# Every other expert load issued through ScalarE's DMA queue

## The edit

The helper that issues an expert load now takes the engine as an argument. SyncE issues the first twelve loads as before, and of the rest those with an even number. ScalarE issues the odd ones inside its expert loop, without a wait of their own: two behind its copies of `raw`, which wait for the fourth chunk of the expert, and one behind its copies to `ysb`, which wait for the sixth. ScalarE's last turn of four experts is written out behind the loop, so that loads beyond the last are left out.

```diff
+    def load_expert(eng, n, it=None):
+        ...
+        eng.dma_start(expert_slot(p), src.rearrange("p a f -> p (a f)")).then_inc(slot_in[SLOT_AT[p]], 16)
...
         with sp.Fori(0, turns) as it:
-            for n in range(AHEAD, AHEAD + BODY):
+            for n in range(AHEAD, AHEAD + BODY, 2):
                 sp.wait_ge(chunk_done, it * BODY + (last_in_slot(n) + 1))
-                load_expert(n, it)
-        for n in range(AHEAD + turns * BODY, NE * PER_E):
+                load_expert(sp, n, it)
+        for n in range(AHEAD + turns * BODY, NE * PER_E, 2):
             sp.wait_ge(chunk_done, last_in_slot(n) + 1)
-            load_expert(n)
-            if n == NE * PER_E - 3:
+            load_expert(sp, n)
+            if n == NE * PER_E - 4:
...
-            with act.Fori(0, NE // UNROLL) as it:
+            def load_odd(it, final, first, behind):
+
+                for q in range(first + 1 - first % 2, behind, 2):
+                    if not final:
+                        load_expert(act, AHEAD + q, it)
+                    elif AHEAD + q + it * BODY < NE * PER_E:
+                        load_expert(act, AHEAD + q + it * BODY)
+
+            def turn(it, final):
                 for i, (u, r) in enumerate(body):
...
                     for j, b in ((0, gate_bank), (1, up_bank)):
                         nc.scalar.activation(raw[:, j, :], b, ACT.Copy).then_inc(raw_ready, 1)
+                    if r == rounds - 1:
+                        load_odd(it, final, u * PER_E, u * PER_E + 4)
                     act.wait_ge(g_ready, n + 1)
                     nc.scalar.activation(sg, gt, ACT.Sigmoid, scale=ALPHA).then_inc(sig_ready, 1)
...
                     for c, lanes in halves:
                         nc.scalar.activation(ysb[halves[i % 2][1], c * 512:c * 512 + 512], out_bank[lanes, :],
                                              ACT.Copy).then_inc(y_ready, 1)
+                    if r == rounds - 1:
+                        load_odd(it, final, u * PER_E + 4, u * PER_E + 6)
+
+            with act.Fori(0, NE // UNROLL - 1) as it:
+                turn(it, False)
+            turn(NE // UNROLL - 1, True)
```

More of the change, by code:

```diff
@@ L406, in in_pairs @@
         return slice(2 * P * (k // 2) + k % 2, 2 * P * (k // 2 + 1), 2)
+    def load_expert(eng, n, it=None):
+        e, k = n // PER_E, n % PER_E
+        p = n % BODY
+        ee = e if it is None else it * UNROLL + e
+        if k < 4:
+            src = w_gu_v[:, bass.ds(ee, 1), k, :]
+        else:
+            src = w_dn_v[:, bass.ds(ee, 1), k - 4, :]
+        eng.dma_start(expert_slot(p), src.rearrange("p a f -> p (a f)")).then_inc(slot_in[SLOT_AT[p]], 16)
     block = ctx.enter_context(nc.Block())
@@ L450, in _ @@
                 sp.dma_start(wkvb, w_kv_b[0].rearrange("p (h n) -> p h n", h=HEADS)).then_inc(kv_here, 16)
[L452 to L461, removed]
         def last_in_slot(n):
```

## What the kernel has to compute

```python
x = x + token_mixer(rms_norm(x, g_attn_norm), ...)
h = rms_norm(x, g_ffn_norm)
# moe_ffn(h): top 4 of 32 experts; for each expert's rows xb:
gu = xb @ w_gu + b_gu                      # w_gu[e]: 1024 x 2048
gate = minimum(gu[..., :1024], 7.0)
up = clip(gu[..., 1024:], -7.0, 7.0)
y = ((up + 1.0) * gate * sigmoid(1.702 * gate)) @ w_d + b_d   # w_d[e]: 1024 x 1024
# x += sum over the row's experts of weight * y, then rms_norm(x, g_final)
```

## Baseline

| What | Value |
|---|---|
| Median of 3 runs | 1126.4 us (1124.89 to 1126.51) |
| The profiled execution's own time | 1125.48 us |
| Its span, first to last instruction | 1123.7 us |
| TensorE busy (matmul) | 1033.5 us, 92% |
| VectorE busy | 285.0 us, 25% |
| ScalarE busy | 258.5 us, 23% |
| Moved by DMA | 432.34 MB, mean 385 GB/s |
| SyncE's queue (q1) | 431.41 MB, 91.8% of the 16 DMA engines' span |
| Mean granted TensorE clock | 0.994 |
| Loads of gate/up chunks into the ring | 112, median 42.8 us from issue to landing |

### Its profile

The page is one execution under the profiler, slowest core; times in us unless marked ns, Lnnn a source line. Parts: engine busy times, 40 slices in busy tenths (PEclk is TensorE's granted clock), DMA queues, the critical chain, the costliest instruction groups (busy, mean ns, idle before and its releaser), DMA issues.

```text
span 1123.7 us, 13593 instructions
## 1 busy us (share of the span) xinstructions
PE 1033.5 (92%) x5323; PEld 502.9 (45%) x5323; DVE 285.0 (25%) x565; ACT 258.5 (23%) x490; POOL 26.0 (2%) x79
## 2 busy tenths in 40 slices
PE   7989999999999999999999999998989898998985
PEld 5968888634343443434343434342424242333333
DVE  6478876211112121111111111111111111101112
ACT  5755554311121111111111121121111111111103
POOL 2040010000000000000000000000000000000000
PEclk9999999899999999999999999999999999999998
DMA  9833269999999999999999999999999999999992
GB/s 335 302 111 149 88 253 351 402 426 428 427 428 429 428 427 428 428 429 428 429 429 428 427 429 429 429 428 428 429 429 429 429 428 428 428 428 429 428 427 123
DMA packets 39986, 432.34 MB, mean 385 GB/s; under 512 B 3971, under 2 KB 5046, under 8 KB 15350
## 3 DMA queue, kind: packets, MB, share of 16 engines
q1 hardware_dynamic: 39664, 431.41, 91.8%
q0 software_dynamic: 224, 0.55, 0.2%
q10 hardware_dynamic: 70, 0.02, 0.0%
HBM read 430.91 MB, written 1.05 MB: 384 GB/s over the span
## 4 chain that ended last, share of the span: by engine, by line
PE 64%; DMA 19%; DVE 8%; SPq 4%; ACT 2%; issue 2%; another core or an unknown queue 1%; DVEq 0%; ACTq 0%
PE psum L1259 62%; DMA ring<-in_w_gu 17%; SPq L461 4%; PE psum L1608 2%; DVE w_lo L858 1%; DMA ring<-in_w_in 1%; DVE small L1207 1%; DVE small L1197 1%; DVE small L1202 1%; DVE small L1208 1%; ACT small L769 1%; DVE small L1204 1%; ACT w_hi L617 0%; PE psum L1598 0%
## 5 line engine op out<-in xcount | busy, mean ns | idle before, releaser
L1259 PE MATMUL psum<-ring,x 128*64 128x512 f32 x1792 | 401.2, 595 | 25.4 <-DMA ring<-in_w_gu 24.2
L1259 PEld LDWEIGHTS psum<-ring,x 128*64 128x64 f32 x1792 | 124.9, 137 | 282.8 <-issue 234.1
L1259 PE MATMUL psum<-arena,small 128*64 128x512 f32 x768 | 171.0, 594 | 27.6 <-DVE small L1208 27.6
L1197 DVE TENSOR_TENSOR small<-psum,small 128x512 f32<-128x512 f32 x32 | 22.1, 692 | 560.7 <-PE psum L1608 560.7
L769 ACT ACTIVATE small<-psum 128x512 f32<-128x512 f32 x64 | 34.7, 594 | 385.0 <-PE psum L1259 385.0
L1259 PEld LDWEIGHTS psum<-arena,small 128*64 128x64 f32 x768 | 53.7, 137 | 141.3 <-issue 100.5
L780 ACT ACTIVATE x<-psum 64x512 f32<-64x512 f32 x64 | 37.9, 592 | 270.3 <-PE psum L1259 269.5
L1259 PE MATMUL psum<-small,hn 128*128 128x128 f32 x544 | 68.6, 286 | 0.9 <-DVE small L1134 0.9
L1259 PEld LDWEIGHTS psum<-small,hn 128*128 128x128 f32 x544 | 67.2, 201 | 1.0 <-issue 1.0
L1259 PE MATMUL psum<-x,small 128*128 128x512 f32 x136 | 65.6, 606 | 1.3 <-ACT x L780 1.3
L1259 PE MATMUL psum<-h_hi,w_hi 128*128 128x256 f32 x192 | 55.8, 291 | 3.4 <-DVE w_lo L858 1.7
(11 more groups left out here) (238 smaller groups left out, 803.5 us busy)
## 6 DMA issues: line engine op xcount, KB each, us to landing
ring<-in_w_gu SPq DMA_DIRECT2D x112, 2048.0 KB, 42.8
arena<-in_w_down SPq DMA_DIRECT2D x48, 2048.0 KB, 39.4
arena<-in_w_gu SPq DMA_DIRECT2D x16, 2048.0 KB, 41.2
ring<-in_w_down SPq DMA_DIRECT2D x16, 2048.0 KB, 36.8
ring<-in_w_in SPq DMA_DIRECT2D x7, 2048.0 KB, 16.2
ring<-in_w_o SPq DMA_DIRECT2D x2, 2048.0 KB, 8.6
ring<-in_w_fox_out SPq DMA_DIRECT2D x1, 2048.0 KB, 7.9
ring<-in_w_mla_out SPq DMA_DIRECT2D x1, 2048.0 KB, 8.7
```

The source lines that it names most:

```text
L1197: nc.vector.tensor_tensor(gt, turned_view[0], bias(0), ALU.add).then_inc(gate_read, 1)
L1259: return nc.tensor.matmul(o, lhsT, rhs, start=start, stop=stop, skip_group_check=True)
```

## A guess before measuring

The prediction took the kernel as bound by its weight loads from 200 us on; 1126.4 us plus 3.6 us for one chunk at the end, all other terms nothing, gave 1130.0 us, range 1123.0 to 1146.0 us.

## Measured

The edit hardly moved the run time (+0.48%).

| What | Before | After |
|---|---|---|
| Median | 1126.4 us (5 runs, 1124.89 to 1127.56) | 1132.66 us (5 runs, 1131.26 to 1133.19) |
| Ratio, after to before | | 1.0048, 95% interval 1.0036 to 1.006 |
| Profiled execution, and its span | 1125.48 us, 1123.7 us | 1131.26 us, 1129.5 us |
| Mean granted TensorE clock | 0.994 | 0.985 |

The kernel became slower by 6.3 us; the spans differ by 5.8 us.

What follows compares the result with a forecast made beforehand.

Steps and rivals of the forecast that it cites:

- Bound by its weight loads, 427 to 428 GB/s from 200 us on: From 200 us on: DMA engines always busy at 427 to 428 GB/s, one 2.097 MB expert load landing every 4.9 us.
- An issue on ScalarE takes 0.33 us and hides in front of the Sigmoid: On ScalarE before each Sigmoid: two issues, 0.66 us, hidden in its 2.60 us wait for VectorE; nothing on the path.
- The DMA engines stay fed: Expert loads: odd ones asked for up to two chunks later, about 10 us, against some 49 us in flight; no cost.
- Pairs of neighbours land together, which costs one chunk of 3.6 us at the end: Last expert's last two gate/up chunks: both loads land at about 1092.1 us, not 4.9 us apart; end moves 3.6 us.
- The last gate/up chunk waits last: Last expert's last gate/up chunk, from 1092.14 us: waits 1.2 us for its load before the change, later load delays the end.
- The down chunks add nothing: Last expert's down chunks: their loads have landed by the time the delayed gate/up chunks are multiplied; no added time.
- The strongest way to no slowdown: At the end, load 188 still lands first, or engines move 0.5% more, giving back 4.6 us: 1125.4 us.
- The worse way: ScalarE issues take 4 us each: 5.4 us an expert, about 100 us over 30 experts; one chance in ten.

## Afterwards

### Why the kernel became slower, and where the prediction was right and wrong

The main cause is the order in which the last loads land. The loads are numbered 0 to 191, six to an expert: 183 is the last gate/up chunk of the last expert but one, 189 that of the last. With two queues the sixteen DMA engines share themselves between them, and an odd load, issued by ScalarE, lands almost together with the even load behind it (183 at 1068.7 us, 184 at 1069.7 us) in place of 4.9 us ahead of it. TensorE takes the loads in order, so it has to wait for load 183, which comes 6.0 us late, and behind it TensorE waits for no load any more, so nothing is left in which to win that back. With the last twelve loads put back on SyncE alone, the kernel took 1128.66 us against 1127.19 us (the kernel before, on the same chip), a loss of 1.5 in place of 6.3 us. With one queue, SyncE issuing everything, and only the last twelve loads in the swapped order (182, 181, 184, 183 and so on), it took 1131.84 us against 1126.56 us (the kernel before, on a second chip), a loss of 5.3 us; its last wait is for load 189, which lands 5.9 us late, so it shows what such an order costs and not the same wait. The rest is 1.1 us of the stream of loads, lost near 220 us: that it was lost is read from the windows (360 in place of 406 GB/s over 10 us), and no run took this loss away alone.

Point by point:

- "Bound by its weight loads, 427 to 428 GB/s from 200 us on": right for the long stretch, not for its start (406 GB/s from 215 to 225 us in the kernel before). It is 428 GB/s from 400 to 1060 us before and after, and each load keeps its lateness from load 28 to load 178, within 0.2 us.
- "An issue on ScalarE takes 0.33 us and hides in front of the Sigmoid": right. It takes 0.34 us, and the wait before the Sigmoid stays 2.60 us in one expert and 1.66 us in the next (1.67 us before). The Trainium skill, "DMA: Bandwidth & Descriptors", section "Issuing engines are not separate DMA queues", says that transfers started by several engines run on the same sixteen DMA engines, and that spreading them saves only the sequencer's issue time. The trace agrees: 428 GB/s with one queue and with two. What SyncE saved brought nothing: from 400 us on, 67 of its 142 issues took 3 to 11.6 us before, and all 72 took 0.33 to 0.43 us after.
- "The DMA engines stay fed": this step failed, by a small amount. It counted 49 us of loads in flight, which holds in the middle of the stage. In the kernel before, load 11 lands at 219.8 us and only loads 12 and 13 are asked for by then, at 215.96 and 219.35 us. In the kernel after, ScalarE's ask for load 13 came at 226.16 us, and 1.1 us of the stream went. That a late ask is dear where the queue is thin was shown with one queue: the same late ask for one load of each expert, holding up the loads behind it too, cut the stream to 205 GB/s from 225 to 235 us and made 1131.81 us against 1127.19 us, and past that point the loads lost nothing more.
- "Pairs of neighbours land together, which costs one chunk of 3.6 us at the end": the mechanism was right and the term was mis-sized. The prediction paired load 188 with 189 behind it, let the even one be late, and charged one chunk's multiplications, 3.6 us. In the run the pairs are 183 and 184, 185 and 186: it is the odd load that is late, by a load of 4.9 us, together with the even one behind it, and 1.1 us of the lost stream, which the prediction had put at nothing, is on top: 6.0 us against 3.6 us.
- "The last gate/up chunk waits last": the wait moved. Its load, 189, lands at 1094.7 us, and TensorE gets to it only near 1098 us. The last wait is for load 183, ended at 1068.7 us. So the 3.6 us were worked out for a wait that doesn't occur, and that 1130.0 us came within 2.7 us of the measured time is in part luck. From there to the copy behind the last gate/up chunk both kernels need the same time, 33.1 us before and 32.9 us after. After, 1.6 us of it is the fall of the clock: behind a wait of 2.65 us the granted clock is 0.50 (1.2 GHz), and twenty multiplications take 7.20 in place of 5.57 us. Before, 1.25 us of it are waits for loads.
- "The down chunks add nothing": right. The last two land at 1104.6 and 1104.2 us, and TensorE takes them up only from 1107.25 us on.
- The strongest way to no slowdown was that load 188 still lands ahead of 189, or that the two queues move more. The first half did come (1089.3 and 1094.7 us) and helped nothing, since the loss was made at load 183; the second didn't, with 428 GB/s as before. The worse way, 4 us for each issue on ScalarE, didn't come either. The range of 1123 to 1146 us held 1132.66 us.

What makes the odd load the late one seems to go back to the start; the landings fit with it, and no run settles it. ScalarE's queue had just run dry there when it asked for load 19 (load 17 landed at 253.8 us, the ask came at 253.84 us), and from the first turn on the two queues keep their step: an odd load stayed 1.0 us ahead of the next even one for 150 loads. With ScalarE asking for one load of each expert 7 us earlier its queue didn't run dry at that point, the two queues landed staggered (183 at 1066.4, 184 at 1071.7 us), no wait for a load from 680 to 1070 us was above 1.6 us, the granted clock of the profiled execution was 0.993, and the time was 1128.5 us against 1127.19 us. With only the first odd load put back on SyncE the queue ran dry again before load 19 and the old step came back in the profiled execution (1132.35 us); the median was 1130.5 us against 1127.19 us, with half of the runs below 1129.7 us. The Trainium skill, "DMA: Bandwidth & Descriptors", section "Queues, rings and completion order", says that each DMA engine goes round-robin between the queues that have work for it, packet by packet. The packet records of the kernel after agree with equal shares: from 600 to 700 us SyncE's queue moved 21.3 MB and ScalarE's 21.5 MB, and of the packets that start in any single microsecond 38 to 60% are ScalarE's. At equal shares a load takes 9.8 us, twice the 4.9 us of a load that has the engines alone. The switch on one engine isn't seen, since the records don't name the engine.

### What to carry to other kernels

When a stage is bound by its DMA stream, a second queue adds no bandwidth, but it changes the order of landing, and a consumer that takes the loads in order pays at the end of the stream by up to one load (4.9 us here), though the long middle shows no loss. Look at two places then: at the end, which load the last wait is for and when it would land with the queues sharing the engines; at the start, how many loads are outstanding when an ask comes later than it did. If two queues are wanted, let the last loads come through one, and have each engine ask as soon as the slot is free, so that neither queue runs dry.

### What the runs showed that was not expected

- The shares are of packets and not of bytes. From 1088 to 1092 us SyncE's queue carries the small load of `g_final`: each queue starts 83 data packets, SyncE's of 4096 bytes (0.34 MB), ScalarE's of 16384 bytes (1.36 MB). So load 189, ScalarE's, lands 2.6 us late and not 6.0 us like the other late odd loads. Even 6.0 us late it would have landed at 1098.1 us, about when TensorE gets to it.
- The step between two queues is kept very exactly: over 150 loads, 735 us, the lateness of the even loads moved from 2.3 to 2.1 us and that of the odd ones by 0.1 us at most (6.0 us).
- Making the waits fewer and longer has a price of its own. The kernel before waited 18 times and at most 1.3 us from 400 to 1060 us, the kernel after 10 times and up to 2.7 us, for the same 21 us in all, and only in the second did the granted clock fall to 0.50 there. It fell six times from 717 to 1069 us, each time within 1.4 us of the end of a wait of 2.7 us; a seventh such wait, up to 892.47 us, left the clock up. With the last twelve loads put back on SyncE the clock fell behind three of six such waits. Five of the falls were made good by the slack of a stage bound by loads; the sixth lay behind the last wait.
- A queue with ten loads outstanding in the middle of the stage had one or two at its start. The same late ask that costs nothing at 700 us cost 5 us of the stream at 228 us.
